# Channel-LayerNorm sums of a fused hybrid attention/convolution layer: channel squares summed by TensorE, and the work around them placed elsewhere

### What is the reference?

```python
def _layer_norm(t, w, b):
    mu = jnp.mean(tf, axis=-1, keepdims=True)
    var = jnp.mean(jnp.square(tf - mu), axis=-1, keepdims=True)
    y = (tf - mu) * lax.rsqrt(var + EPS)
    return (y * w + b)

z = a * jax.nn.sigmoid(g)
z = lax.conv_general_dilated(z, conv_w[:, None, :], ..., feature_group_count=CONV_WIDTH) + conv_b
y_b = silu(_layer_norm(z, ln_w, ln_b)) * silu(gate_b)
y   = concatenate([y_a, y_b], axis=-1) @ w_out
x   = x + gate[:, None, :] * y
```

### What was edited?

VectorE adds channel tiles 0 and 1 into `lnA` and 2 and 3 into `lnB`, and `ln_mean` accumulates both by matmul. The squares are not added by VectorE: `ln_squares` sums each of the four tiles over its partitions by matmuls with 32 columns of ones, each into its own 32 PSUM partitions; ScalarE copies the two banks to `lnA`, and `ln_var` sums them over the partitions (each sum stands there 32 times, hence `512 * 32`). The small matmuls stand at later steps; the taps of the convolution are dealt out in other numbers; ScalarE's squares, the split of the last weight pieces, `variances`, `scale_diagonal` and GpSimd's power change their place in the order.

```diff
@@ gpsimd
+            gp.wait_ge(d_var, 1)
+            link(gp.tensor_scalar(tiny[:, 0:8], ssx[:, :], 1.0 / (512 * 32), EPS, ALU.mult, ALU.add))
+            gp.tensor_tensor(rsx[:, :], tiny[:, 0:8], mhalf[:, 0:8], ALU.pow).then_inc(g_rstd, 1)
             w_lo(24)
-            gp.wait_ge(d_var, 1)
-            link(gp.tensor_scalar(tiny[:, 0:8], ssx[:, :], 1.0 / 512, EPS, ALU.mult, ALU.add))
-            gp.tensor_tensor(rsx[:, :], tiny[:, 0:8], mhalf[:, 0:8], ALU.pow).then_inc(g_rstd, 1)
             w_lo(25)
@@ tensor
             def ln_mean():
-                pe.wait_ge(d_sum, 3)
+                pe.wait_ge(d_s01, 1)
+                pe.wait_ge(d_s23, 1)
                 pe.wait_ge(d_cp, 14)
                 for half in range(2):
-                    last = pe.matmul(ps[:, half, :], ones[:, :], lnA[:, half * HALF:(half + 1) * HALF], start=True, stop=True)
+                    sl = slice(half * HALF, (half + 1) * HALF)
+                    pe.matmul(ps[:, half, :], ones[:, :], lnA[:, sl], start=True, stop=False)
+                    last = pe.matmul(ps[:, half, :], ones[:, :], lnB[:, sl], start=False, stop=True)
                 last.then_inc(p_mean, 1)
+            def ln_squares():
+                pe.wait_ge(a_sq, NCT)
+                pe.wait_ge(d_dm, NCT)
+                for half in range(2):
+                    sl = slice(half * HALF, (half + 1) * HALF)
+                    for ct in range(NCT):
+                        last = pe.matmul(ps[32 * ct:32 * ct + 32, half, :], ones[:, 0:32], sq[ct][:, sl],
+                                         start=True, stop=True)
+                last.then_inc(p_sq, 1)
             def ln_var():
-                pe.wait_ge(d_sq, NCT - 1)
+                pe.wait_ge(a_lv, 1)
                 pe.wait_ge(a_att, NT)
                 for t in range(NT):
-                    last = pe.matmul(pv[:, t:t + 1], sq[0][:, t * P:(t + 1) * P], ones[:, 0:1], start=True, stop=True)
+                    last = pe.matmul(pv[:, t:t + 1], lnA[:, t * P:(t + 1) * P], ones[:, 0:1], start=True, stop=True)
                 last.then_inc(p_var, 1)
...
-                        if (m, half, k) == (5, 1, 1):
+                        if (m, half, k) == (5, 1, 7):
                             ln_mean()
-                        if (m, half, k) == (6, 0, 2):
+                        if (m, half, k) == (6, 1, 2):
+                            ln_squares()
+                        if (m, half, k) == (6, 1, 6):
                             ln_var()
-                        if (m, half, k) == (6, 1, 2):
+                        if (m, half, k) == (7, 0, 6):
                             ln_scale()
...
-            wait_split(pe, 12, 0)
+            wait_split(pe, 12)
@@ scalar
+                if n == 14:
+                    for ct in range(NCT):
+                        act.wait_ge(d_dm, ct + 1)
+                        if ct == 2:
+                            act.wait_ge(p_mean, 1)
+                        act.activation(sq[ct], conv_out[ct], ACT.Square).then_inc(a_sq, 1)
                 if n == 7:
                     w_hi(15)
...
-                if n == 13:
-                    for ct in range(NCT):
-                        ...
-                        act.activation(sq[ct], conv_out[ct], ACT.Square).then_inc(a_sq, 1)
                 if n == 13:
                     w_hi(24)
+                    w_hi(25)
                 if n == 14:
-                    w_hi(25)
+                    act.wait_ge(p_sq, 1)
+                    act.activation(lnA[:, :].rearrange("p (a n) -> p a n", a=2), ps[:, :, :], ACT.Copy).then_inc(a_lv, 1)
@@ vector
-            def channel_sum(i):
-                dve.wait_ge(d_conv, conv_done(i, "summed taps", 15))
-                ...
-                dve.tensor_tensor(lnA[:, :], conv_out[0] if i == 1 else lnA[:, :], conv_out[i], ALU.add).then_inc(d_sum, 1)
+            def s01():
+                dve.wait_ge(d_conv, conv_done(1, "summed taps", 15))
+                dve.wait_ge(p_PV, NT)
+                dve.tensor_tensor(lnA[:, :], conv_out[0], conv_out[1], ALU.add).then_inc(d_s01, 1)
+            def s23():
+                dve.wait_ge(d_conv, len(conv_order))
+                dve.wait_ge(p_PV, NT)
+                dve.tensor_tensor(lnB[:, :], conv_out[2], conv_out[3], ALU.add).then_inc(d_s23, 1)
-            def square_sums():
-                for ct in range(1, NCT):
-                    dve.wait_ge(a_sq, ct + 1)
-                    ...
-                    dve.tensor_tensor(sq[0], sq[0], sq[ct], ALU.add).then_inc(d_sq, 1)
...
+                if n == 15:
+                    scale_diagonal()
                 if n > 8:
                     gate(n - 9, 1)
                 if n == 13:
                     minus_mean()
-                    square_sums()
...
                 if 0 <= b3 < NT:
                     denominators(b3)
-                    if n > 3:
-                        conv(2)
+                    conv(1)
                 if n == 10:
-                    conv(9)
+                    conv(15)
                 if n == 11:
                     conv(12)
-                    channel_sum(1)
+                    s01()
...
-                        conv(5 if n == 3 else 4)
+                        conv(4)
...
                     if n == 12:
-                        conv(len(conv_order) - done[0] - 5)
-                        channel_sum(2)
-                    if n == 14:
-                        variances()
-                        scale_diagonal()
+                        conv(len(conv_order) - done[0])
                     gate(n - 8, 0)
...
                 if n == 12:
-                    conv(5)
-                    channel_sum(3)
+                    s23()
...
+                if n == 14:
+                    variances()
```

More of the change, by code:

```diff
@@ L169, in build @@
         d_ylo, d_fin = sem("d_ylo"), sem("d_fin")
-        d_sum, g_rstd, d_gp = sem("d_sum"), sem("g_rstd"), sem("d_gp")
+        d_s01, g_rstd, d_gp = sem("d_s01"), sem("g_rstd"), sem("d_gp")
         p_rows, p_xT, p_ada, p_main = sem("p_rows"), sem("p_xT"), sem("p_ada"), sem("p_main")
         p_gcol, p_gbc, p_T, p_S, p_PT, p_PV = sem("p_gcol"), sem("p_gbc"), sem("p_T"), sem("p_S"), sem("p_PT"), sem("p_PV")
-        p_mean, p_var, p_bc, p_out = sem("p_mean"), sem("p_var"), sem("p_bc"), sem("p_out")
-        d_wlo = sem("d_wlo")
+        p_mean, p_sq, p_var, p_bc, p_out = sem("p_mean"), sem("p_sq"), sem("p_var"), sem("p_bc"), sem("p_out")
+        a_lv, d_wlo = sem("a_lv"), sem("d_wlo")
         a_cols, a_ssx, a_h32, a_hi, a_tanh = sem("a_cols"), sem("a_ssx"), sem("a_h32"), sem("a_hi"), sem("a_tanh")
@@ L188, in build @@
         d_cp, d_nmx, d_rden, d_gate, d_ya = sem("d_cp"), sem("d_nmx"), sem("d_rden"), sem("d_gate"), sem("d_ya")
-        d_gdiag, d_sq, d_dm, d_var, d_ldiag, d_e, d_v, d_yb, d_o, d_link = (
-            sem("d_gdiag"), sem("d_sq"), sem("d_dm"), sem("d_var"), sem("d_ldiag"), sem("d_e"), sem("d_v"),
+        d_gdiag, d_s23, d_dm, d_var, d_ldiag, d_e, d_v, d_yb, d_o, d_link = (
+            sem("d_gdiag"), sem("d_s23"), sem("d_dm"), sem("d_var"), sem("d_ldiag"), sem("d_e"), sem("d_v"),
             sem("d_yb"), sem("d_o"), sem("d_link"))
@@ L826, in _ @@
                     out_step(i, k)
-            wait_split(pe, 12)
             for i in range(2 * NT - 1):
@@ L1068, in _ @@
                 if n == 13:
-                    for ct in range(NCT):
-                        act.wait_ge(d_dm, ct + 1)
-                        if ct == 2:
-                            act.wait_ge(p_mean, 1)
-                        act.activation(sq[ct], conv_out[ct], ACT.Square).then_inc(a_sq, 1)
-                if n == 13:
                     w_hi(24)
+                    w_hi(25)
                 if n == 14:
-                    w_hi(25)
+                    act.wait_ge(p_sq, 1)
+                    act.activation(lnA[:, :].rearrange("p (a n) -> p a n", a=2), ps[:, :, :], ACT.Copy).then_inc(a_lv, 1)
                     act.wait_ge(p_gbc, 1)
@@ L1402, in minus_mean @@
                                              op1=ALU.add).then_inc(d_dm, 1)
-            def square_sums():
-                for ct in range(1, NCT):
-                    dve.wait_ge(a_sq, ct + 1)
-                    if ct > 1:
-                        dve.wait_ge(d_sq, ct - 1)
-                    dve.tensor_tensor(sq[0], sq[0], sq[ct], ALU.add).then_inc(d_sq, 1)
             def variances():
```

### What did one profiled run look like?

One profiled execution on the slowest core, in us unless ns is written; L12 is line 12 of the kernel. 1 busy time (PEld: TensorE's weight loads), 2 busy tenths in 40 slices (PEclk: granted clock), 3 DMA queues, 4 the chain that ended last, 5 costly groups with the idle time before them and its releaser, 6 DMA issues.

```text
span 447.4 us, 5696 instructions
## 1 busy us (share of the span) xinstructions
PE 417.6 (93%) x2039; PEld 326.9 (73%) x2039; DVE 337.8 (76%) x556; ACT 206.6 (46%) x457; POOL 123.6 (28%) x142
## 2 busy tenths in 40 slices
PE   0779997999999999999999999999799998999997
PEld 0458875887888888767876676687477786888886
DVE  0779768499999989999989797799864998322222
ACT  1636477303502047777777979414324787100000
POOL 1400040001260532354504409943031564100000
PEclk9969999999999999999999999999889999999999
DMA  6999937400890000004012649967245056971111
GB/s 183 327 288 273 367 128 241 136 0 9 239 188 7 6 7 7 9 6 142 1 48 47 122 83 132 172 59 156 33 94 96 0 160 187 261 169 57 58 51 47
DMA packets 62425, 51.39 MB, mean 115 GB/s; under 512 B 19178, under 2 KB 57374, under 8 KB 62397
## 3 DMA queue, kind: packets, MB, share of 16 engines
q1 hardware_dynamic: 46492, 41.59, 31.0%
q0 software_dynamic: 15904, 9.44, 16.1%
HBM read 46.82 MB, written 4.19 MB: 114 GB/s over the span
## 4 chain that ended last, share of the span: by engine, by line
PE 54%; DVE 24%; ACT 4%; issue 3%; POOL 2%; DMA 1%; DVEq 0%; ACTq 0%; POOLq 0%
PE pm L545 6%; PE pm L546 5%; PE pm L547 5%; PE pm L734 4%; PE pm L736 4%; PE pm L735 4%; PE pm L801 3%; PE pm L800 3%; PE pm L802 3%; DVE z L1270 3%; PE ps L669 3%; DVE cacc L1257 2%; PE tr L800 2%; DVE cacc L1250 2%; PE tr L801 2%
## 5 line engine op out<-in xcount | busy, mean ns | idle before, releaser
L545 PE MATMUL pm<-h,wts 128*128 128x512 f32 x224 | 93.1, 416 | 3.5 <-DVE h L1173 2.0
L546 PE MATMUL pm<-h,wts 128*128 128x512 f32 x224 | 88.4, 395 | 0.0
L547 PE MATMUL pm<-h,wts 128*128 128x512 f32 x224 | 88.3, 394 | 0.0
L545 PEld LDWEIGHTS pm<-h,wts 128*128 128x128 f32 x224 | 42.8, 191 | 19.3 <-issue 5.6
L547 PEld LDWEIGHTS pm<-h,wts 128*128 128x128 f32 x224 | 42.7, 191 | 9.3
L546 PEld LDWEIGHTS pm<-h,wts 128*128 128x128 f32 x224 | 42.8, 191 | 8.7 <-issue 1.0
L874 ACT ACTIVATE wts<-raw 128x1024 fp32r<-128x1024 f32 x30 | 31.2, 1051 | 34.7 <-PE pm L547 10.4
L734 PE MATMUL pm<-wts,h 128*128 128x256 f32 (+1 forms) x128 | 45.9, 358 | 0.0
L418 POOL DMA_DIRECT2D wts<-in_w_in x22 | 28.7, 2695 | 62.0 <-ACT wts L876 62.0
L736 PE MATMUL pm<-wts,h 128*128 128x256 f32 (+1 forms) x128 | 43.1, 337 | 0.0
L735 PE MATMUL pm<-wts,h 128*128 128x256 f32 (+1 forms) x128 | 43.1, 336 | 0.0
(11 more groups left out here) (200 smaller groups left out, 908.6 us busy)
## 6 DMA issues: line engine op xcount, KB each, us to landing
raw<-in_w_in SPq DMA_DIRECT2D x18, 512.0 KB, 6.6
slab<-in_w_ada SPq DMA_DIRECT2D x16, 512.0 KB, 7.3
xs<-in_x SPq DMA_DIRECT2D x8, 512.0 KB, 7.4
raw<-in_w_ada SPq DMA_DIRECT2D x8, 512.0 KB, 4.6
xr<-in_x SPq DMA_DIRECT2D x8, 512.0 KB, 4.4
out<-xr SPq DMA_DIRECT2D x15, 256.0 KB, 2.2
wts<-in_w_in POOLq DMA_DIRECT2D x6, 512.0 KB, 7.8
raw<-in_w_in SPq DMA_DIRECT2D x16, 128.0 KB, 2.8
```

The source lines that it names most:

```text
L545: pe.matmul(out, hi_w, hi_x, start=first, stop=False)
L546: pe.matmul(out, lo_w, hi_x, start=False, stop=False)
L547: return pe.matmul(out, hi_w, lo_x, start=False, stop=last)
```

### What were the times without the change?

| | before |
|---|---|
| time, median of 3 runs | 449.1 us (446.34 to 449.54) |
| profiled execution: its own time / its span | 449.1 us / 447.4 us |
| PE busy, share of the span | 417.6 us, 93% |
| DVE busy | 337.8 us, 76% |
| ACT busy | 206.6 us, 46% |
| POOL busy | 123.6 us, 28% |
| PE busy, 300 to 316 us | 13.06 of 16.00 us |
| granted clock of PE, 300 to 316 us / 316 to 330 us / 330 to 340 us / 340 to 354 us | 1.00 / 0.87 / 0.85 / 1.00 |
| starts of two steps of a gate projection, three matmuls each | 341.35 and 342.03 us |

### Faster or slower?

Slower: a run takes 1.1% more time than it did.

The changed kernel takes 452.72 us (median of 4 runs, 452.26 to 455.18) against 449.22 us before: a ratio of 1.0112, 95% interval 1.0082 to 1.0143. The forecast was 447.0 us with a range up to 452.0 us; the change makes the kernel slower by about 1.1%.

The account below looks back on a forecast made before the run. TensorE and VectorE take turns as the bound. TensorE saves about 6 to 7 us, pays for the doubled mean and `ln_squares`, and ends the gates about 3 us earlier; about 1.7 us reach the end: 447.0 us, range 442.0 to 452.0 us.

Parts of the forecast that it names:

- the other dealing of the taps: VectorE's convolution taps, dealt to the stages in other numbers: counted as nothing.
- Products into different column groups overlap: TensorE, `ln_squares`: products into different columns overlap, so sixteen instructions on four column groups take about 2 us.
- the strongest rival: 32-column products run one after another, 6.9 us; `ln_scale` ends near 348 us; 452.5 us; slower by over 1%: 0.16.
- TensorE loses its waits and slow clock at the mean: Mean six steps later: its 2.6 us wait, 0.6 us before `ln_var`, some 3 us slow clock go; about 6 to 7 us.
- About 1.7 us of it reach the end: TensorE ends the gates about 3 us earlier; `normed` starts near 343 instead of 344.87 us, so about 1.7 us reach the end.
- was to end near 343 us: End of `ln_scale`: from about 313 us at the old mean's place, 28 steps of 0.68 us and 10.5 us of matmuls.
- an end of `ln_scale` at 348 us: If the 32-column products run one after another: VectorE's tail starts 3.4 us late, time 452.5 us.

### Why was the prediction wrong?

**Main cause of the measured time.** The kernel is slower because the convolution's taps are dealt out otherwise, not because of the norm. With the new norm and the old taps it took 448.94 us, 1.0015 times the kernel before (0.9989 to 1.0042); with the old norm and the new taps 454.27 us, 1.0133 times (1.0059 to 1.0208); the full change 452.72 us, 1.0112 times (1.0082 to 1.0143).

The mechanism is in the busy times. A tap is one VectorE instruction of the convolution, one per 0.66 us in a row. Between 140 and 282 us, beside the attention, TensorE is the bound (busy 140.97 of 142 us before, 140.38 us after) and VectorE has room. Before, VectorE is busy there for 130.79 us, after for 127.25 us, 3.5 us less; the other kernels give 130.25 us with the old dealing and 127.31 to 127.33 us with the new. In six of the stages beside the attention one tap less is issued. When VectorE comes to the denominators of the last block, 136.9 to 137.2 us behind the instruction `gcol` in all seven traces, 157 of the 200 taps have been issued by the old dealing and 151 by the new. Six taps, 4.0 us, are left over for the stretch behind it, in the changed kernel five of them in the row of taps ahead of the last masks and one further on. There VectorE stood still for only 3.3 us of 41 us up to the end of its last channel sum (2.65 us for the masks, 0.65 us for a gate), and TensorE waits for its results: between 284 and 325 us 2.5 to 3.4 us more in every kernel with the new dealing than in the one with the same norm and the old dealing. With the old norm the last channel sum ends 3.4 and 4.3 us later for it, where six taps make 4.0 us; with the new norm, which has one channel sum of 1.2 us less, 2.4 to 3.3 us later, where 2.8 us would be the sum. The granted clock does not explain the loss: among executions with a mean granted clock of 0.995 or more, those of the kernel before took 447.03 to 449.00 us and those of the changed kernel 451.81 to 455.18 us.

**The step that failed** is the term that the forecast put at nothing: the other dealing of the taps. No reason was given for it; the total of taps is the same, but what counts is the stretch in which each stands: free beside the attention, at about full price behind it. Measured, the term is about 1%, some 4 us: with the new norm the ratio to the kernel before is 1.0112 with the new taps and 1.0015 with the old ones, and with the old norm the new taps alone give 1.0133. The trace of the kernel before already had both halves: TensorE waiting 2.6 us for the last channel sum, and VectorE with 11 of 142 us unused beside the attention.

**The one long gap could not be filled.** In the kernel before VectorE stands still for 2.65 us while GpSimd masks the last block, and the row of sixteen taps in place of eleven reaches into that time. But the select of 128x512 then took 3.97 us instead of 0.77 us, ending 0.5 us behind the last tap, and VectorE stood still for 2.52 us anyway. Made to stop its taps for the masks, it let the select finish in 0.79 us. Each of these taps reads two tensors from SBUF, and the select reads one. The Trainium skill, page "SBUF — State Buffer", section "Who interferes with whom", says that a VectorE instruction with two SBUF inputs contends with a GpSimd instruction that reads SBUF. The trace agrees: 3.97 us beside such taps against 0.77 us. The hold-up here lasted through five of them.

**The held-up mask was not the price**, though it was my first theory. With VectorE made to stop its taps for the masks, the select was quick and the changed kernel still took 453.09 us: TensorE waited 2.88 us for a gate instead of 2.16 us for the mask. With five taps moved behind those gates it waited 2.34 us for the next gate, and the kernel took 454.51 us. Three places for the same five taps, three different waits of TensorE (a mask, a gate, the next gate), the same loss within the intervals (ratios 1.0112, 1.0102, 1.0128).

**"Products into different column groups overlap": right.** The sixteen instructions of `ln_squares`, the matmuls against 32 columns of ones, took 1.9 us where about 2 us were forecast and 6.9 us feared. Those 6.9 us were the strongest rival, given 452.5 us. They did not come true, and that the time came near to that figure is coincidence. The Trainium skill, page "TensorEngine Tiling (Array Packing)", section "Key Properties", says that different tiles of the array can execute in parallel. The trace agrees: sixteen instructions took 1.9 us, as long as the four of `ln_scale`, which use all 128 columns.

**"TensorE loses its waits and slow clock at the mean": right, but other waits came for them.** The wait of 2.6 us ahead of the mean is gone in the changed kernel, and the mean's instructions take 591 ns each, not 1058 ns; the granted clock from 316 to 340 us is 1.00 instead of 0.85 to 0.87. In the changed kernel TensorE waits 3.6 us for the mask and the gates ahead of the mean instead, and its clock is 0.83 from 290 to 300 us. With the new norm and the old taps these waits are 0.9 us and the clock is 1.00 in both stretches.

**"About 1.7 us of it reach the end": too much.** With the new norm and the old taps the kernel took 0.9989 to 1.0042 times the time before, so the norm's part is worth between 0.1% gained and 0.4% lost. `ln_scale`, the matmuls that bring the norm's factor to all partitions, was to end near 343 us. In that kernel's trace it ended at 344.9 us, and `normed` started there; less the 0.55 us by which that execution ran later from the start, 344.4 us, where `normed` had started at 344.87 us before. So 0.5 us was gained at this point and none is seen in the medians. Three terms were short. TensorE came to the mean at 317.7 us (318.2 less 0.55), not at 317.1 us. The way from the old mean's place to the new place of `ln_scale` is 29 steps, not 28, which is 0.7 us. And from the mean to the end of `ln_scale` it took 26.7 us, where 23 steps and the 10.5 us of small matmuls make 26.1 us. Together that is 1.9 us on top of the 342.5 us to which the forecast's terms add up, and it leaves 0.5 us of gain. What the norm's part frees on TensorE is given back by the later place of `ln_scale`, on which VectorE now waits 2.54 us. Two further slips are small: 449.1 us less 1.7 us is 447.4 us and not 447.0 us, and an end of `ln_scale` at 348 us would have made VectorE's tail 3.1 us late and not 3.4 us.

### What carries over to other kernels?

When a change re-deals filler work between stages, price each piece by the stage that it leaves and the one that it enters: work taken out of a stretch where its engine has room and put where its engine sets the pace costs about its full duration, even though the sum is unchanged (here six taps of 0.66 us, 4.0 us, and about 4 us lost). A busy time per stretch for that engine, before and after, shows it in one line. An idle gap that an engine has because it waits for another may not be free to fill, if the two compete: look at how long the other's instruction takes once the gap is filled. And when a wait is removed and an equal one appears at the next releaser, stop chasing waits and count work.

### What did the runs show of the hardware?

- In the last attention blocks (from 225 us on) a GpSimd select of 128x512 took 0.63 to 0.80 us where no VectorE instruction with two SBUF inputs ran beside it for more than 0.2 us, and 3.97 and 3.99 us in the two kernels in which VectorE ran five more back-to-back taps beside it; it ended 0.5 us after the last of them. The taps themselves kept their 0.74 to 0.76 us. In the changed kernel a select that began beside one VectorE subtraction of two SBUF tensors (1.21 us) took 1.19 us and also ended 0.5 us after it. Elsewhere in the kernel before the two shared the time: a select took 0.97 us and the taps beside it 0.94 and 1.12 us instead of 0.75 us. What decides between the two stays open.
- A wait of 2.2 us for the mask was followed by a granted clock of 0.83 (290 to 300 us) in the changed kernel and of 1.00 in the kernel with the old norm and the new taps. Ahead of the mean, waits of 2.56 and 3.33 us were followed by four instructions that took 3.61 and 3.78 us (the kernel before, and the one with the old norm and the new taps), but a wait of 3.09 us by the same four in 1.98 us (the old norm with five taps moved behind the gates). A fall of the clock behind a given wait is not certain.
